# Norms split into a centred part and a later gain and bias, and a second mixer that takes the products of x first

## The edit

The inner seven norms make one pass over each tile (centre and scale) and release it. Gain and bias are applied to the transpose as it leaves PSUM, from a column per feature loaded by small DMAs, and to x itself later, inside the next phase. The splits of the untransposed x move from the boundary into the router's chain. There are fewer idle products, and ScalarE touches the square root's table ahead of the last work of a phase. In the second mixer the pieces change their order: pieces 0 and 1 of x, turn of the memory, pieces 2 and 3 of x (q is the fourth), then keys and values. Cut to its core:

```diff
     def dve_layer_norm(dve, n, ln, from_part):
         dve_moments(dve, n, B.x, 512, 2, from_part)
-        dve.wait_ge(sem("gb_in"), 32 * ln)
-        dve_normalise(dve, n, B.x, B.gb[:, 0, :], B.gb[:, 1, :], s.x_ready)
+        if ln == len(phases):
+            ...
+        dve.wait_ge(sem("std"), n + 1)
+        link(dve, "dve_chain", nc.vector.reciprocal(B.small[:, 44:46], B.small[:, 44:46]))
+        for t in range(NT):
+            nc.vector.tensor_scalar(B.x[:, t, :], B.x[:, t, :], B.small[:, 40 + 2 * t:41 + 2 * t],
+                                    B.small[:, 44 + t:45 + t], SUB, MUL).then_inc(s.x_ready, 1)
+    def dve_gain_bias(dve, ph):
+        ...
+        dve.wait_ge(sem("x_turned"), ph.ln + 1)
+        for t in range(NT):
+            link(dve, "dve_chain", nc.vector.tensor_tensor(B.x[:, t, :], B.x[:, t, :], B.gb[:, 0, :], MUL))
+            nc.vector.tensor_tensor(B.x[:, t, :], B.x[:, t, :], B.gb[:, 1, :], ADD).then_inc(sem("x_done"), 1)
+        dve.wait_ge(sem("x_done"), NT * ph.ln)

     def turn_x(n):
-            nc.scalar.copy(B.xT[:, 0:4, :], PS[:, 0:2, :].rearrange("p b (k c) -> p (b k) c", c=S)).then_inc(s.xT_ready, 1)
+            for k in range(4):
+                ins = nc.scalar.activation(B.xT[:, k, :], PS[:, k // 2, (k % 2) * S:(k % 2 + 1) * S], ACT.Identity,
+                                           scale=gain_column(0, k), bias=gain_column(1, k))
-            nc.vector.tensor_copy(B.xT[:, 4:8, :], PS[:, 2:4, :].rearrange("p b (k c) -> p (b k) c", c=S)).then_inc(s.xT_ready, 1)
+            for k in range(4, 8):
+                ins = nc.vector.tensor_scalar(B.xT[:, k, :], PS[:, k // 2, (k % 2) * S:(k % 2 + 1) * S],
+                                              gain_column(0, k), gain_column(1, k), MUL, ADD)

     def pe_before_turn(pe, ph):
-            pe_idle_work(pe, 0, 7)
+            pe_idle_work(pe, 0, 5)
-            pe_idle_work(pe, 0 if ph.kind == "even" else piece_bank(ph, len(ph.pieces)), 6)
+            pe_idle_work(pe, 0 if ph.kind == "even" else piece_bank(ph, len(ph.pieces)), 3)
     def pe_router(pe, ph):
-        pe_idle_work(pe, 7, 5)
+        pe_idle_work(pe, 7, 1)

     def dve_router(dve, ph):
+        dve_gain_bias(dve, ph)
         ...
         lk(v.reciprocal(c2(3), c2(3)))
+        dve_x_half(dve, ph, 0)
         dve.wait_ge(sem("counted"), ph.r + 1)
         ...
             dve_pair_pick(dve, ph, 0)
+            dve_x_half(dve, ph, 1)
             for kg in range(2):
                 dve_block(dve, ph, 0, 0, kg)

     def pe_pair_gather(pe, ph, j, half):
-        for dc in range(4):
-            k = 4 * half + dc
+        for part, made_ in ((B.xhi, "x_hi"), (B.xlo, "x_lo")):
             for t in range(NT):
-                for part in (B.xhi, B.xlo):
+                if j == 0:
+                    pe.wait_ge(sem(made_), NT * ph.r + t + 1)
+                for dc in range(4):
+                    k = 4 * half + dc

     first_mixer, pe (sgu is true for M0 alone):
+            if not sgu:
+                pe_piece(pe_, ph, 0, (x_hi, x_lo), turned=True)
+                pe_piece(pe_, ph, 1, (x_hi, x_lo), turned=True)
+                all_taken(pe_, ph, 1)
             pe_.wait_ge(sem("mem_in"), 16 * (r + 1))
             ...
             pe_.wait_ge(sem("memT"), 2 * (r + 1))
-            pe_piece(pe_, ph, 0, memT, turned=True)
-            pe_piece(pe_, ph, 1, memT, turned=False)
-            for k in range(2, out_at):
-                pe_piece(pe_, ph, k, (x_hi, x_lo), turned=(k == q_at or not sgu))
+            if not sgu:
+                for k in (2, 3):
+                    pe_piece(pe_, ph, k, (x_hi, x_lo), turned=True)
+            pe_piece(pe_, ph, kv_at, memT, turned=True)
+            pe_piece(pe_, ph, kv_at + 1, memT, turned=False)
+            if sgu:
+                for k in range(2, out_at):
+                    pe_piece(pe_, ph, k, (x_hi, x_lo), turned=(k == q_at))

     first_mixer, act:
             else:
-                for k in (2, 3, 4):
+                for k in range(3):
                     act_piece(act_, ph, k + 1)
-                    act_take(act_, ph, k, lambda b0, b1, k=k: SC.copy(cx[k - 2][:, 0:2, :], two(b0)))
+                    act_take(act_, ph, k, lambda b0, b1, k=k: SC.copy(cx[k][:, 0:2, :], two(b0)))
+                    if k == 0:
+                        turned_mem()
```

More of the change, by code:

```diff
@@ L154, in program @@
     B.con = sb("con", [P, NCON])
-    B.small = sb("small", [P, 160])
+    B.small = sb("small", [P, 176])
     B.posm = sb("posm", [P, NT, 24])
@@ L598, in act_expert_phase @@
         act_silu(act, ph, last)
+        act_preload(ACT.Sqrt)
         act_down_hi(act, ph, last, 0)
@@ L646, in step @@
                 dve_turned(dve, ph, prev)
+            if (i, u) == (None, 1):
+                dve_gain_bias(dve, ph)
         each_unit(dve, ph, step)
@@ L793, in pe_wide_phase @@
         pe_router(pe, ph)
-        pe.wait_ge(sem("x_lo"), NT * (ph.r + 1))
         for half in range(2):
@@ L986, in dve_wide_phase @@
                 dve_wide_y(dve, ph, e - 1)
-            for block in (U + D)[1:] + nG[:1]:
+            for block in (U + D)[1:]:
                 dve_wide_block(dve, ph, block)
@@ L990, in dve_wide_phase @@
                 dve_list_overflow(dve, ph)
-            for block in nG[1:2]:
+            for block in nG[:2]:
                 dve_wide_block(dve, ph, block)
@@ L1142, in pe_packed_phase @@
         pe_router(pe, ph)
-        pe.wait_ge(sem("x_lo"), NT * (r + 1))
         for half in range(2):
@@ L1437, in pe_router, with act_x_half, dve_x_half @@
         pe.matmul(PS[:, ph.lg_bank + 1, 2 * E:3 * E], ones, M[:, 1, :], start=False, stop=True).then_inc(sem("counted"), 1)
[L1439 to L1450, removed]
+    def act_x_half(act, ph, t):
+        act.wait_ge(sem("x_done"), NT * ph.ln - NT + t + 1)
+        nc.scalar.copy(B.xhi[:, t, :], B.x[:, t, :]).then_inc(sem("x_hi"), 1)
+    def dve_x_half(dve, ph, t):
+        dve.wait_ge(sem("x_hi"), NT * ph.r + t + 1)
+        nc.vector.tensor_tensor(B.xlo[:, t, :], B.x[:, t, :], B.xhi[:, t, :].bitcast(F32),
+                                SUB).then_inc(sem("x_lo"), 1)
     def act_router(act, ph):
@@ L1454, in act_router @@
         act.wait_ge(s.xT_ready, ph.n_xT)
+        act_preload(ACT.Sigmoid if isinstance(ph, Packed) else ACT.Exp)
+        act_x_half(act, ph, 0)
         if isinstance(ph, Packed):
@@ L1458, in act_router @@
                                  ACT.Sigmoid).then_inc(sem("sig"), 1)
+            act_x_half(act, ph, 1)
             return
+        act_x_half(act, ph, 1)
         early = slab_blocks(ph, 0, 0, 0) + slab_blocks(ph, 0, 0, 1)[:2]
@@ L1795, in dve_normalise, with gain_column, act_preload @@
                                            in1=bias, op0=MUL, op1=ADD).then_inc(done, 1)
+    def gain_column(q, k):
+        return B.small[:, 160 + 8 * q + k:161 + 8 * q + k]
     def dve_layer_norm(dve, n, ln, from_part):
         dve_moments(dve, n, B.x, 512, 2, from_part)
-        dve.wait_ge(sem("gb_in"), 32 * ln)
-        dve_normalise(dve, n, B.x, B.gb[:, 0, :], B.gb[:, 1, :], s.x_ready)
-        dve.wait_ge(s.x_ready, NT * ln)
+        if ln == len(phases):
+            dve.wait_ge(sem("gb_in"), 64 * ln)
+            dve_normalise(dve, n, B.x, B.gb[:, 0, :], B.gb[:, 1, :], s.x_ready)
+            dve.wait_ge(s.x_ready, NT * ln)
+            return
+        dve.wait_ge(sem("std"), n + 1)
[3 more added lines that the diff above has]
+                                    B.small[:, 44 + t:45 + t], SUB, MUL).then_inc(s.x_ready, 1)
+        dve.wait_ge(s.x_ready, NT * ln)
+    def dve_gain_bias(dve, ph):
+        if not ph.ln:
+            return
+        dve.wait_ge(sem("gb_in"), 64 * ph.ln)
+        dve.wait_ge(sem("x_turned"), ph.ln + 1)
[3 more added lines that the diff above has]
+        dve.wait_ge(sem("x_done"), NT * ph.ln)
+    def act_preload(function):
+        nc.scalar.activation(B.small[:, 152:153], ones[:, 0:1], function)
     def pe_idle_work(pe, bank, count):
@@ L1831, in act @@
             act_.wait_ge(sem("x_turned"), n + 1)
-            nc.scalar.copy(B.xT[:, 0:4, :], PS[:, 0:2, :].rearrange("p b (k c) -> p (b k) c", c=S)).then_inc(s.xT_ready, 1)
+            if n == 0:
+                nc.scalar.copy(B.xT[:, 0:4, :], PS[:, 0:2, :].rearrange("p b (k c) -> p (b k) c", c=S)).then_inc(s.xT_ready, 1)
+                return
+            act_.wait_ge(sem("gb_in"), 64 * n)
+            for k in range(4):
+                ins = nc.scalar.activation(B.xT[:, k, :], PS[:, k // 2, (k % 2) * S:(k % 2 + 1) * S], ACT.Identity,
+                                           scale=gain_column(0, k), bias=gain_column(1, k))
+            ins.then_inc(s.xT_ready, 1)
         def dve(dve_):
             dve_.wait_ge(sem("x_turned"), n + 1)
-            nc.vector.tensor_copy(B.xT[:, 4:8, :], PS[:, 2:4, :].rearrange("p b (k c) -> p (b k) c", c=S)).then_inc(s.xT_ready, 1)
+            if n == 0:
```

(72 more changed lines are left out.)

12 lines of the change are left out of this document (6 added, 6 removed).

## What the kernel has to compute

```python
def layer_norm(v, gain, bias):                       # v = ALPHA * x + h
    return (v - mean(v)) / sqrt(var(v) + 1e-5) * gain + bias

def second_mixer(x, mem, w_in_b, conv_w, w_kv, w_out):
    k, v = split(mem @ w_kv)                         # 256 x 1024 times 1024 x 1024
    b, c, xx, q = split(x @ w_in_b)                  # four pieces of 512 columns
    conv = b * causal_taps(c * xx, conv_w)           # three taps
    att = softmax(q @ k.T * scale) @ v               # four heads
    return concat(conv, att) @ w_out

def experts(x, router_w, w_gate, w_up, w_down):      # E0, E1 (16 experts), E2 (8)
    weights, chosen = route(x @ router_w)
    return sum_e weights[e] * (silu(x_e @ w_gate[e]) * (x_e @ w_up[e])) @ w_down[e]
```

## Baseline

| what | value |
|---|---|
| time, median of 3 runs | 2415.93 us (2414.8 to 2418.36) |
| profiled execution: time / span | 2415.83 us / 2414.0 us |
| TensorE (PE) busy | 2247.2 us, 93% |
| VectorE (DVE) busy | 1800.2 us, 75% |
| ScalarE (ACT) busy | 1479.8 us, 61% |
| granted TensorE clock, mean | 0.957 |
| HBM traffic | 257 GB/s over the span |
| PE busy from 467 to 484 us (E0 to M1) | 10.66 of 17.00 us |
| PE busy from 484 to 540 us (start of M1) | 52.40 of 56.00 us |

### One profiled run, no edit

The page is one execution under the profiler, slowest core; times in us unless marked ns, Lnnn a source line. Parts: engine busy times, 40 slices in busy tenths (PEclk is TensorE's granted clock), DMA queues, the critical chain, the costliest instruction groups (busy, mean ns, idle before and its releaser), DMA issues. The chain is left out here.

```text
span 2414.0 us, 29268 instructions
## 1 busy us (share of the span) xinstructions
PE 2247.2 (93%) x11144; PEld 1822.3 (75%) x11144; DVE 1800.2 (75%) x2132; ACT 1479.8 (61%) x1840; POOL 21.0 (1%) x38
## 2 busy tenths in 40 slices
PE   7889999798899997997999698999999999999996
PEld 5767888677678885865887466788888888888885
DVE  2568999636789996656554565898888988989897
ACT  2438888424488884432443253787787777777774
POOL 0000000000000000000000000000000000000000
PEclk9979999899899998999999798999999999999998
DMA  8259999544599985415562106898999989999892
GB/s 262 89 205 364 356 350 346 176 139 137 198 354 350 357 313 171 153 36 201 171 218 93 57 1 226 298 385 324 389 329 336 384 324 366 353 335 384 325 362 88
DMA packets 314767, 621.80 MB, mean 258 GB/s; under 512 B 12908, under 2 KB 107852, under 8 KB 314624
## 3 DMA queue, kind: packets, MB, share of 16 engines
q1 hardware_dynamic: 310560, 607.38, 70.3%
q0 software_dynamic: 3632, 12.26, 1.5%
q10 hardware_dynamic: 432, 0.23, 0.0%
HBM read 618.77 MB, written 1.06 MB: 257 GB/s over the span
## 5 line engine op out<-in xcount | busy, mean ns | idle before, releaser
L923 DVE TENSOR_TENSOR block_lo<-gu_raw,block_hi 128x1024 fp32r<-128x1024 f32 x396 | 468.6, 1219 | 62.3 <-ACT block_hi L836 55.4
L836 ACT CAST block_hi<-gu_raw 128x1024 fp32r<-128x1024 f32 x396 | 410.6, 1052 | 78.8 <-PE ps L732 40.2
L732 PE MATMUL ps<-block_hi,xe_hi 128*128 128x512 f32 x792 | 315.3, 398 | 0.6 <-DVE xe_lo L948 0.6
L732 PE MATMUL ps<-block_hi,xe_lo 128*128 128x512 f32 x792 | 310.5, 392 | 0.0
L732 PE MATMUL ps<-block_lo,xe_hi 128*128 128x512 f32 x792 | 309.9, 391 | 0.0
L1310 DVE TENSOR_TENSOR block_lo<-gu_raw,block_hi 128x1024 fp32r<-128x1024 f32 x256 | 298.4, 1217 | 9.5 <-ACT block_hi L1199 7.8
L923 DVE TENSOR_TENSOR block_lo<-dn_raw,block_hi 128x1024 fp32r<-128x1024 f32 x198 | 235.2, 1222 | 40.2 <-ACT block_hi L836 36.6
L1199 ACT CAST block_hi<-gu_raw 128x1024 fp32r<-128x1024 f32 x256 | 252.4, 1049 | 10.8 <-PE ps L1061 9.5
L836 ACT CAST block_hi<-dn_raw 128x1024 fp32r<-128x1024 f32 x198 | 203.9, 1049 | 39.5 <-PE ps L732 37.0
L1061 PE MATMUL ps<-block_hi,pair_x 128*128 128x512 f32 x512 | 205.9, 402 | 0.0
L1061 PE MATMUL ps<-block_lo,pair_x 128*128 128x512 f32 x512 | 202.2, 395 | 0.0
(11 more groups left out here) (417 smaller groups left out, 4118.5 us busy)
## 6 DMA issues: line engine op xcount, KB each, us to landing
gu_raw<-moe_w_gate SPq DMA_DIRECT2D x99, 1024.0 KB, 8.5
gu_raw<-moe_w_up SPq DMA_DIRECT2D x99, 1024.0 KB, 8.4
dn_raw<-moe_w_down SPq DMA_DIRECT2D x99, 1024.0 KB, 9.1
gu_raw<-w_gate SPq DMA_DIRECT2D x64, 1024.0 KB, 7.3
gu_raw<-w_up SPq DMA_DIRECT2D x64, 1024.0 KB, 7.4
dn_raw<-w_down SPq DMA_DIRECT2D x64, 1024.0 KB, 7.3
gu_raw<-even_w_in SPq DMA_DIRECT2D x12, 1024.0 KB, 10.8
gu_raw<-ffn_w_gate SPq DMA_DIRECT2D x11, 1024.0 KB, 5.4
```

The lines of the kernel that those rows point to most:

```text
L732: mm = pe.matmul(PS[:, part, :], (B.xehi, B.xelo)[pa][e % 2][:, k, :], (B.whi, B.wlo)[pw][:, b, (k % 2) * 512:(k % 2 + 1) * 512], start=(k ...
L836: nc.scalar.copy(B.whi[:, wide_buffer(ph, block), :], src).then_inc(s.dn_hi if block[2] == 2 else s.gu_hi, 1)
L923: nc.vector.tensor_tensor(B.wlo[:, b, :], wide_raw(ph, *block)[0], B.whi[:, b, :].bitcast(F32), SUB).then_inc(s.dn_lo if block[2] == 2 els ...
```

## Timing with the edit

The changed kernel takes 2389.39 us (median of 4 runs, 2385.93 to 2390.19), the one before 2415.8 us (median of 4, 2414.8 to 2418.36). The profiled execution took 2385.93 us (span 2383.6), 3.5 us under its median, so its trace shows some 3 us more gain than the medians do.

A forecast was written before the change was run, and what follows sets the result against it. Between phases TensorE was taken to wait for VectorE's norm chain. Four boundaries at 2.4 us and three at 0.7 give 11.7; the second mixer's 2.5 makes 14.2 us gained, so 2402 us, range 2395 to 2410.

The forecast's parts named there:

- plain boundaries: Four of the seven phase boundaries, those outside the expert phases: 2.4 us gained at each.
- the second mixer's order: Second mixer: starting on x before the memory's turn, taps hidden behind key and value products, net gain about 2.5 us.
- The second pass becomes a tensor_scalar, both tiles are ready about 2.8 us earlier: Norm chain at seven boundaries: first pass (2.47 us) goes, second (2.48 us) becomes tensor_scalar at 694 ns per tile.
- 0.4 us more for the transpose in four pieces, 2.4 us for each boundary: At boundaries, four scaled pieces per engine replace one copy of xT, costing about 0.4 us and leaving 2.4 us gain.
- The three expert phases keep 0.7 us each, 2.4 less 1.6 for the x_lo subtractions in the router's chain: Expert phases: subtractions of 2.36 us move into the router's chain, 0.8 us fill a wait, 1.6 us are lost.
- Fewer idle products may cost some tenths: Expert phases: cooler clocks after fewer idle products may cost some tenths of a us.
- Gain and bias should hide behind TensorE's work: Inside the phases: later gain and bias, some 5 us of VectorE each time, should hide behind TensorE's work.
- The forecast stall of 3.5 us: Second mixer: the next piece's high and low parts start only behind the memory's turn, a stall of 3.5 us.
- the memory's turn (2): Second mixer: the memory's turn now stands in the middle of the order and costs about 2 us.
- the start 5.5 us sooner: Second mixer: the new order starts on x about 5.5 us sooner after the turn.
- The strongest way to a slower kernel: Half clock at phase starts, VectorE delays in M2 and M3: 4 us at six boundaries, 2426 us; slower chance 0.04.

## Looking back

### Why the forecast had the direction right and the size wrong

The change gained 26.4 us, forecast were 14. Two parts carry it. The shorter norms, with gain and bias moved out of TensorE's way, are worth 21.3 us beside the fewer idle products of the changed kernel: with the old norms put back the kernel took 2410.7 instead of 2389.4 us. And an order inside the last expert phase, E2, that the forecast never mentioned is worth 6 to 7 us: put back in the changed kernel it cost 6.8 us (2396.2 us), added alone to the kernel before it gained 5.9 (2408.9 against 2414.8 us).

An estimate from the traces and the medians together: of the 12 us that the forecast missed, this order is about 6. The starts of the three expert phases are 5 to 6 more (8.3 us in the profiled executions, forecast 2.1). The plain boundaries and the second mixer's order gave some 4 us less than forecast. About 4 us remain that no step accounts for.

- **The step that failed most: the sum had no term for E2's list of overflowing experts** (those that more tokens chose than one pass holds). The diff moves ScalarE's wait for that list from E2's first step to its second, and VectorE makes the list ahead of the first block of the next slab (a group of weight blocks). The forecast counted the boundaries and the second mixer and nothing else. Before, TensorE was empty for 4.97 us behind this wait, 30 us into E2; after, for 0.88 us. E2 gained 9.9 us against 0.7 forecast, 5.5 of it with this order alone. With some 6 us more the forecast would have been 2396 us, at the lower end of its range.
- **The second pass becomes a tensor_scalar, both tiles are ready about 2.8 us earlier: right.** The turn starts 2.62 us sooner at all seven boundaries. One tile takes 812 ns instead of about 1240; the forecast's 694 ns came from an instruction with other operands. The Trainium skill, "VectorE: DVE Perf Modes", section "Mode 2×_2P — use both read ports for one tensor", says that a one-source op in SBUF can use both read ports on the same tensor, and an op with a second tensor can't; the trace agrees in direction, with 812 ns against 1.24 us for the same tile.
- **0.4 us more for the transpose in four pieces, 2.4 us for each boundary: mis-sized.** It costs 0.6 to 0.7 us. At the boundaries of M2, F and M3, from the moments to the first product, the whole change gained 1.7, 2.3 and 1.5 us. The turn itself took 0.3 and 0.4 us longer at M2 and M3 and 0.3 less at F.
- **The three expert phases keep 0.7 us each, 2.4 less 1.6 for the x_lo subtractions in the router's chain: near at E1, wrong at E0 and E2.** From the moments to the first expert's product E0 gained 3.1 us, E2 3.2, and E1 2.0 in the profiled execution but 0.6 to 1.3 in three other kernels that keep the short norms. The forecast charged the subtractions to the router's chain and did not credit their going from the boundary. There they had held VectorE's copy of the transpose after the turn was done, so the logits (the router's products) start 3.3 us sooner and not 2.4. The charge itself is 2.1 us at E0 and 1.5 at E1 from the logits' end to the first expert's product (21.0 after 19.0 and after 19.5 us), and nothing at E2 (15.0 after 15.3): there idle products had held up the count of the chosen until 3.4 us after the choice was made. At E0 the logits also took 5.17 instead of 7.01 us, at a granted clock of 0.70 instead of 0.50 (its lower level, 1.2 GHz).
- **Fewer idle products may cost some tenths: right in sum.** With five instead of one behind each router the kernel took 2388.9 us, no difference. In E2 those four more delay the count by 2.8 us and win it back by a gather at the higher clock. The idle products ahead of the turn were not put back alone.
- **Gain and bias should hide behind TensorE's work: right, but in the second mixer only in the new order.** In the old order the 4.9 us of gain and bias stood ahead of the scores, which then waited 9.1 us instead of 4.2; the kernel took 2408.3 us, not all of it for this reason, as later phases with the same program were slower too. In the new order they fall into the products of keys and values, and the scores wait 0.8 us.
- **About 2.5 us from the second mixer's order: mis-sized if taken alone.** Alone in the kernel before it gained 0.9 us in that phase and nothing that the whole time shows (2412.9 against 2414.8 us, ratio 1.0001, interval 0.9988 to 1.0013). The forecast stall of 3.5 us was measured as 3.5, the memory's turn (2) as 1.9, and the start 5.5 us sooner as 5.3. With the 4.2 us that the scores waited these terms add up to some 4 us; the forecast took 2.5 and did not say what the rest was for. What had no term here is the clock: the four pieces of x took 51.0 us at a granted clock of 0.88, where they had taken 45.6 at 1.00, and the keys, no longer at the start, gave back 2.2. In the changed kernel the low clock behind the stall came in one trace (25.3 us for two pieces at 0.89) and not in another of the same program (22.9 us at 1.00). The interplay with gain and bias was missing from the forecast too.
- **The strongest way to a slower kernel**, gain and bias in VectorE's chains and a cold start of each phase, did not come: M2 and M3 were 0.7 and 3.3 us shorter.

The parts sum to more than the whole. Added to the kernel before, E2's order gained 5.9 us and the second mixer's 1.9 by the medians, not clear of noise, which leaves 18 to 21 us to the short norms with the fewer idle products and the moved subtractions; the forecast had 11.7 for these. With the old norms alone put back, all the rest together gained nothing measurable (2410.7 against 2414.1 us, ratio 1.0003), though E2's order is in it with about 6 us. Part of what the rest lost shows in its trace: a long norm behind few idle products leaves TensorE empty for 4.55 instead of 1.97 us ahead of the turn, and at E1, F and E2 the turn then takes 3.5 to 3.7 us instead of the 2.3 of the kernel before. The dense phase F, in which little else of the change is left then, took 212.7 instead of 209.0 us, while it moves by 0.2 us among three kernels that share its old program. The router's chain with the x_lo subtractions in it is longer too: at E1 it is 21.0 us from the logits' end to the first expert's product, before the change it was 19.5. So the fewer idle products pay only beside the shorter norm.

Two things stay open. The move of the x_lo subtractions, the new order of the gather, the fewer idle products ahead of the turn and the early touch of the square root's table were not run alone. And where stretches of half clock fall inside stages whose program did not change was seen but not steered: E1 took 331.5 us in the changed kernel's trace and 337.3 us in that of a kernel whose program is the same up to E2. In the kernel before, such a stretch lay over E1's last products. The same piece of E1's work in 14 us of the span, first in the kernel before, then in the changed one (windows: length, busy us and records of PE, its weight loads, DVE, ACT and POOL, granted clock, DMA share, GB/s):

```profile
919.00:933.00 14.00, 11.34 (x46) 9.58 (x45) 7.01 (x8) 6.51 (x9) 0.00 (x0) 0.76 1.06 337
```

```profile
905.00:919.00 14.00, 11.33 (x58) 9.34 (x57) 8.40 (x10) 6.47 (x9) 0.00 (x0) 1.00 1.10 348
```

TensorE is busy for the same 11.3 us, with 46 products at a clock of 0.76 and with 58 at full clock. The profiled execution was the fastest of its four, and most of E1's 6.9 us is this one run's.

### What to carry to other kernels

Price every hunk (every changed place) of a diff, also those without arithmetic: one moved wait in a stage that is TensorE-bound nearly all the time was about a quarter of this gain, and it shows in the trace as one long idle entry in front of a product. An affine step that only postpones the release of a tensor can be applied at its readers, if the engine that makes it up later has slack there; look for that slack and reorder for it, as the second mixer does. When work leaves a chain, ask both what it costs where it goes and what had waited behind it where it was. And idle products are best set by the length of the gap that they bridge; four more behind the router changed nothing here, three for a long norm left TensorE empty for 4.55 us.

### What the runs showed of the hardware that was not expected

- A VectorE tensor_scalar over 128 x 1,024 float32 in SBUF with two per-partition operands took 812 ns, one with constants in their place 694 ns.
- Idle products delayed and warmed by the same amount: in E2 eight more of them in the trace put the count off by 2.8 us, and the first expert's product came within 0.03 us of where it was without them.
- Four scaled copies of 128 x 256 out of PSUM took 1.90 us on VectorE and another four 1.93 us on ScalarE, one plain copy of 128 x 1,024 took 1.22 and about 1.0 us.
- One program does not take one time in each phase: E1 took 331.5 and 337.3 us, M1 132.7 and 130.0, with TensorE's stretches of half clock in different places.
- Touching the square root's table early saved no load in the expert phases but added one to each (28 loads in the whole trace instead of 25). The trace of the changed kernel has it at E1's end, then the scaled copy, then a second load:

```profile
921.13 1.28 ACT L1838 ACT_TABLE_LOAD   x1
...
923.89 1.11 ACT L1234 ACTIVATE y_hi<-ps,pair_wc 128x1024 fp32r<-128x1024 f32 x1 [1.27 <-issue]
925.02 1.28 ACT L1794 ACT_TABLE_LOAD   x1
```

ScalarE's queue passes a branch between the scaled copy and the second load. In the mixers and in F, without one, the early touch is the only load ahead of the square root. That the branch brings the second load is not shown. Neither load is waited for: the square root comes at 935.0 us.
